# Down weights of the experts through GpSimd's software queue

### What does this kernel compute?

```python
def moe_experts(h, eid, wt, w_gate, w_up, w_down):
    ...
    def run_block(args):
        xblk, e = args
        return (jax.nn.silu(xblk @ w_gate[e]) * (xblk @ w_up[e])) @ w_down[e]
    ...
# w_gate, w_up: (2, 32, 1024, 512); w_down: (2, 32, 512, 1024)
y = merge_branches((y_a, y_b, y_c), p[..., GATE0:], w_branch[l], w_out[l])
x = x + mod[:, 2] * y
```

### Which lines change?

SP no longer issues down blocks of the main expert loops; GpSimd does, under the same waits, each as its own transfer. The loads for extra blocks stay with SP. GpSimd issues the first down block once `ml_y` allows it and the second at `br_done`, ahead of the row of shifts. SP issues the next expert's gate and up without first waiting for `mo_d`.

```diff
--- before.py
+++ after.py
@@ -555,6 +555,11 @@
             for h in range(2):
                 eng.dma_start(dst[:, h, :], buf[64 * h:64 * h + 64, :]).then_inc(s_.sem, 16)
 
+        def load_down(eng, l, s, e):
+
+            src = w_down[bass.ds(l * E + e, 1), :, :].rearrange("a p f -> (a p) f")
+            eng.dma_start((slotA, slotB)[s][:, 8192:12288], src).then_inc(dn_full[s], 16)
+
         def wait_alone(eng, s, value):
 
             eng.wait_ge(s, value)
@@ -609,13 +614,15 @@
 
                     if i == 1:
                         sp.wait_ge(*since(ml_y[l], H * (2 - l)))
-                    expert(l, 0, 0, gu_full[0], dn_full[0], (i - 1,))
+                    if i < 3:
+                        expert(l, 0, 0, gu_full[0], dn_full[0], (i - 1,))
                 for s in range(2):
                     load(base_br[l] + BRG + s, wout[l * OUTG + s])
 
                 sp.wait_ge(*since(br_done[l], BRG + 2))
                 for i in range(3):
-                    expert(l, 1, 1, gu_full[1], dn_full[1], (i,))
+                    if i < 2:
+                        expert(l, 1, 1, gu_full[1], dn_full[1], (i,))
                     if i + 2 < OUTG:
                         load(base_br[l] + BRG + 2 + i, wout[l * OUTG + 2 + i])
                 if l == 0:
@@ -629,8 +636,6 @@
                     for s in range(2):
                         wait_alone(sp, *since(mo_gu[l], 2 * j + (s - 1)))
                         expert(l, s, 2 * j + s, gu_full[s], dn_full[s], (0, 1))
-                        wait_alone(sp, *since(mo_d[l], 2 * j + (s - 1)))
-                        expert(l, s, 2 * j + s, gu_full[s], dn_full[s], (2,))
                         if l == 0:
                             wait_alone(sp, *since(mo_y[l], 2 * j + (s - 1)))
                             store(sp, 2 * j + (s - 2), yS[s], mo_st[l][s])
@@ -2409,9 +2414,16 @@
                     pool.dma_start(sh_dram[w].rearrange("(c p) -> p c", p=P), modT[:, l, 3 * KC:4 * KC, w],
                                    allow_slow_non_contiguous=True).then_inc(sh_st[l].sem, 16)
                 pool.wait_ge(*since(sh_st[l], 32))
+                pool.wait_ge(*since(ml_y[l], H * (2 - l)))
+                load_down(pool, l, 0, 0)
                 pool.wait_ge(*since(br_done[l], BRG + 2))
+                load_down(pool, l, 1, 1)
                 pool.dma_start(shift_row.rearrange("p w n -> p (w n)"),
                                sh_dram.rearrange("w n -> (w n)").partition_broadcast(P)).then_inc(sh_ld[l].sem, 16)
+                with pool.Fori(1, E // 2) as j:
+                    for s in range(2):
+                        wait_alone(pool, *since(mo_d[l], 2 * j + (s - 1)))
+                        load_down(pool, l, s, 2 * j + s)
                 if l == 1:
                     continue
                 pool.wait_ge(s_spare, 16 * SPARE)
```

### What does the profiler show before the change?

How to read it: one execution, slowest core, us unless ns; L and a number is a source line. 1 busy time by engine, 2 the same in 40 slices (tenths; PEclk the granted TensorE clock), 3 DMA queues, 4 the chain that set the end, 5 groups by cost and what they waited for, 6 DMA issues and landing times.

```text
span 2164.3 us, 23561 instructions
## 1 busy us (share of the span) xinstructions
PE 2017.9 (93%) x9082; PEld 1078.3 (50%) x9082; DVE 747.5 (35%) x1689; ACT 409.8 (19%) x833; POOL 44.9 (2%) x66
## 2 busy tenths in 40 slices
PE   5999999999998999999999499999888999999997
PEld 2466444566445333333333348787777444444443
DVE  2895223375323311111111487234543311121113
ACT  3111223332001111111111221233301111011001
POOL 1110000000000000000000210000000000000000
PEclk8999999999998999999999799999899999999999
DMA  9863111110353699999998374331055799999995
GB/s 383 301 247 122 61 68 49 38 40 30 140 213 128 273 428 428 429 428 429 429 427 369 128 274 175 117 117 59 35 217 216 306 427 428 427 429 428 428 427 212
DMA packets 59919, 557.85 MB, mean 258 GB/s; under 512 B 6720, under 2 KB 6720, under 8 KB 25664
## 3 DMA queue, kind: packets, MB, share of 16 engines
q1 hardware_dynamic: 46384, 502.49, 56.5%
q0 software_dynamic: 13456, 54.28, 6.9%
HBM read 543.37 MB, written 13.39 MB: 257 GB/s over the span
## 4 chain that ended last, share of the span: by engine, by line
PE 87%; DVE 5%; DMA 3%; ACT 3%; issue 1%; POOL 0%; SPq 0%; ACTq 0%; DVEq 0%; POOLq 0%
PE psum L672 84%; PE psum L675 2%; ACT mix L1348 1%; DMA slotB<-wmod_dram 1%; DMA ring<-wbr_dram 1%; ACT slotA L1348 1%; DMA slotA<-crow_dram 1%; ACT slotB L1348 0%; DVE slotA L1867 0%; DMA mix<-y_rows,slotI 0%; DVE xT L2353 0%; DVE slotA L1895 0%; DVE slotA L1726 0%; DVE slotA L1785 0%; DVE mix L1788 0%
## 5 line engine op out<-in xcount | busy, mean ns | idle before, releaser
L672 PE MATMUL psum<-hT,ring 128*128 128x512 f32 (+1 forms) x1664 | 586.1, 509 | 10.4 <-ACT hT L1348 9.0
L672 PEld LDWEIGHTS psum<-hT,ring 128*128 128x128 f32 x1664 | 315.1, 193 | 245.1 <-issue 222.7
L1348 ACT ACTIVATE mix<-psum 128x256 f32<-128x256 f32 (+2 forms) x224 | 113.4, 521 | 919.7 <-PE psum L672 895.6
L672 PE MATMUL psum<-slotA,mix 128*64 128x512 f32 x1024 | 229.5, 595 | 0.8 <-ACT mix L1348 0.8
L672 PE MATMUL psum<-slotB,mix 128*64 128x512 f32 x1024 | 229.5, 595 | 0.5 <-issue 0.5
L2202 DVE CUSTOM_DVE_ANT_0 slotB<-slotB,slotA 128x1024 f32<-128x1024 f32 x160 | 183.7, 1220 | 26.0 <-ACT slotA L1348 25.8
L2180 DVE TENSOR_TENSOR mix<-mix,psum 64x512 f32<-64x512 f32 x64 | 44.3, 692 | 425.6 <-ACT mix L1348 425.6
L672 PEld LDWEIGHTS psum<-slotA,mix 128*64 128x64 f32 x1024 | 71.0, 137 | 136.3 <-issue 136.3
L672 PEld LDWEIGHTS psum<-slotB,mix 128*64 128x64 f32 x1024 | 70.9, 137 | 136.2 <-issue 136.2
L672 PE MATMUL psum<-mix,ring 128*128 128x512 f32 (+1 forms) x384 | 128.6, 494 | 9.0 <-DMA ring<-wbr_dram 5.0
L672 PE MATMUL psum<-hT,mix 128*64 128x512 f32 x512 | 116.0, 595 | 0.0
(11 more groups left out here) (225 smaller groups left out, 1644.5 us busy)
## 6 DMA issues: line engine op xcount, KB each, us to landing
slotA<-w_gate_dram SPq DMA_DIRECT2D x32, 2048.0 KB, 9.8
slotA<-w_up_dram SPq DMA_DIRECT2D x32, 2048.0 KB, 14.2
slotA<-w_down_dram SPq DMA_DIRECT2D x32, 2048.0 KB, 11.1
slotB<-w_gate_dram SPq DMA_DIRECT2D x32, 2048.0 KB, 9.8
slotB<-w_up_dram SPq DMA_DIRECT2D x32, 2048.0 KB, 14.2
slotB<-w_down_dram SPq DMA_DIRECT2D x32, 2048.0 KB, 11.8
ring<-win_dram SPq DMA_DIRECT2D x52, 1024.0 KB, 4.8
slotB<-wmod_t_dram POOLq DMA_DIRECT2D x40, 1024.0 KB, 7.3
```

The source lines that it names most:

```text
L672: return nc.tensor.matmul(o, a, b, start=start, stop=stop)
L1348: return nc.scalar.activation(o, i, f, bias=bias, scale=scale, accum_out=accum)
```

### What were the times without the change?

| | |
|---|---|
| profiled execution, its own time | 2166.03 us |
| span in the profile | 2164.3 us |
| mean granted TensorE clock | 0.972 |
| PE busy | 2017.9 us (93%) |
| DVE, ACT, POOL busy | 35%, 19%, 2% |
| DMA | 557.85 MB, mean 258 GB/s |
| hardware queue q1 | 502.49 MB, 56.5% of 16 engines |
| software queue q0 | 54.28 MB, 6.9% of 16 engines |
| gate, up, down blocks into slotA, issue to landing (median) | 9.8, 14.2, 11.1 us |
| branch products (`psum<-mix,ring`) | 128.6 us busy, 9.0 us idle before, of it 5.0 us for `ring<-wbr_dram` |

### What was expected?

In the expert stages TensorE was taken to set the pace, with transfers leaving almost nothing over. Sum: 2163.7 + 2.6 (layer 1 stall) - 2 (first down block) + 2 (second) = 2166 us, range 2160 to 2184.

### What happened to the run time?

Slower: a run takes 0.99% more time than it did.

The changed kernel takes 2186.02 us (median of 4, 2184.37 to 2188.03) beside 2164.01 us (median of 4) of the kernel before: a ratio of 1.0099, 95% interval 1.0087 to 1.0111, so about 22 us slower. The profiled execution took 2184.37 us.

What follows compares the result with a forecast made beforehand.

Steps and rivals of the forecast that it cites:

- Transfers leave almost nothing over in the expert stages, TensorE sets the pace: Both expert stages: TensorE 97% and 100% busy at full clock, DMA engines moving 428 GB/s at a share of 1.01.
- The queues share, a down block delays its up block by up to 4.9 us: Expert stages: a down block asked for 7.2 us after its up block delays that up block by its own 4.9 us.
- Layer 0's loop has room, no stall: Layer 0's expert loop: up blocks land after 14.2 us, leaving more room than in layer 1, so no stall.
- A stall of 2.6 us, once, spread over layer 1's last experts: Layer 1's last experts: 2.3 us to spare against a 4.9 us delay; backlog builds by 0.2 us per expert.
- The first down block gains up to 3 us (2 in the sum): Layer 1 branch product: first down block moves ahead of the branch weights' last loads, up to 3 us gained.
- The second down block beside the output projection's weights, up to 4 us: Stage borders: second down block competes with the output projection's weights, up to 4 us lost, 2 in the sum.
- The strongest way to a slower end: software-queue blocks move less efficiently: Both expert stages: every byte 2% dearer makes them transfer-bound, about 2180 us; chance of slower 0.35.

### Why was the prediction wrong?

The main cause of the 22 us is the changed place of the first two down blocks of each layer, above all that of the first, which now goes ahead of branch weights that TensorE waits for; the 30 in each expert loop cost less. With those two back in the sync engine's queue and the rest with GpSimd the kernel took 2170.7 us, 5.4 over the kernel before; with only those two in the software queue it took 2182.0 us, 16.8 over.

- **Transfers leave almost nothing over in the expert stages, TensorE sets the pace: right for the kernel before, whose engines moved 428 GB/s.** After the change they moved 427 to 429 GB/s, and in layer 1 the transfers set the pace from the 12th step on.
- **The queues share, a down block delays its up block by up to 4.9 us: right.** Up blocks that were issued from 1840 to 1890 us landed after 21.6 and 21.9 us in place of 17.2, up to 4.7 us later.
- **Layer 0's loop has room, no stall: right.** Its first gate load to its last took 443.81 us, before 443.70.
- **A stall of 2.6 us, once, spread over layer 1's last experts: right in kind, too small.** From layer 1's first gate load of the loop to the output store it was 4.5 us, and 5.9 us in the run where GpSimd loads the down blocks of the loops alone. The stall began in the middle of the layer, at the 12th of 29 steps between gate loads. That step and the 16 behind it took 3.0 us more in all, near the forecast: TensorE then went at the 14.7 us that three blocks take. Two parts were left out. The last step, which was shorter before (14.15 us), took 14.58, and behind it another 1.0 us was lost: the last expert's gate and up products started only when its up block had landed, 21.57 us after the issue.
- **The first down block gains up to 3 us (2 in the sum): this step failed.** The forecast moved the block out of the way of the last branch weights and did not ask what else is loaded at its new moment. The branch products' stretches (layer 0 from ring load 2 to 4, layer 1 from ring load 2 to the first output-projection load) lost 7.2 and 3.2 us. The event that frees its buffer is the last mixer output, and the same output lets TensorE finish the products that free the ring, so SP asks for the next branch weights 0.7 us later. Those 768 KB then landed after 9.17 us in place of 4.33, the wait of 5.9 us brought TensorE's clock down to 0.50, and the next products took 2.4 us longer. In SP's single queue the order was fixed: both ring loads first, the weight block of an expert behind them. With the block asked for 16 us later through the same software queue, layer 0's stretch took 15.11 us, as before (15.05, changed kernel 22.25); so the moment is shown to be the cause in layer 0. In layer 1 the block then fell beside a later branch load and the stretch lost 4.9 us in place of 3.2.
- **The second down block beside the output projection's weights, up to 4 us: right in size, booked at 2.** The stretch that holds it in layer 1 lost 4.1 us; a load of the output projection landed after 10.91 us, TensorE waited 2.8 us for it and went on at a granted clock of 0.78 and 0.65 (1655 to 1658 and 1658 to 1661 us). That the second block alone did it was not tried: with the first block later or in pieces the same stretch lost 5.7 and 2.4 us. Layer 0 lost nothing there; its loads of the output projection are 15.5 us apart and layer 1's 7.8, which is the likely reason.
- **The strongest way to a slower end: software-queue blocks move less efficiently. It did not happen:** the engines moved 427 to 429 GB/s as before. The price was one of order, and at 2186.0 us it was higher than that rival's 2180.

By terms, in profiled stretches: forecast +2.6 (loop) - 2 (first block) + 2 (second block) = +2.6; measured +4.5 (loop and end), +10.4 (branch products) and +4.1 (output projection) = +19.0. The first block's sign makes 12.4 of the 16.4 us between them.

### What carries over to other kernels?

A single queue is also an order: in the kernel before, the small branch loads that TensorE waits for stood ahead of the large block that had time, whenever its buffer came free. Before moving a load to a second queue, ask at each of its moments, the first ones ahead of a loop above all, which other load is asked for within its transfer time and whether an engine waits for that one; a block of 2 MB is 4.9 us of all engines. And count a wait of TensorE with the slower clock that follows it: here 5.9 us of waiting cost another 2.4. Where the transfers of a step take about as long as its work (14.7 and 14.55 us here), a fixed delay uses up the spare time, and from then on every step is the longer of the two.

### Not expected of the hardware

- A load asked for 0.7 us after a large one of another queue was delayed by 4.84 us, nearly the 4.9 us that the large one takes of all engines; one asked for 0.2 us after it (layer 1) by 2.86 us. In layer 0 the block's packets started by 558 us and those of the ring load only after 561; in layer 1 the ring load had moved 57 packets before 1596 us and the block 2. That the short lead decides this was not tried by itself.
- In some windows the engines moved like numbers of packets of both queues (40 and 39 in 2 us), so the queue with 16 KB rows had 2.8 times the bytes of that with 6 KB rows. In another case, with the first down block asked for 0.6 us after a branch load, the software queue moved 93 packets and the hardware queue 25 in 4 us, and the branch load took 8.84 us in place of 5.57. The runs show no single rule for it.
- A down block that GpSimd asked for at 2092.94 us had nothing to show at 2096: from 2092 to 2096 us the software queue moved 1 packet, the hardware queue 117. Down blocks gained little from a queue of their own, and this start is part of it: 14.9 us to landing beside 16.7 near the end of layer 1, and 11.7 beside 11.1 in the median.
